# Attention units of all query tiles in every RWKV chunk, and the samples' cached values in four column quarters

## The edit

The units are put in another order: every chunk now holds eight units of one head pair r = c, two of each query tile, in the order of query tiles 3, 3, 2, 1, 2, 1, 0, 0. As units of all query tiles add to `oT` before their compressed branch is there, `oT` is cleared first, and `block_out` adds where it copied.

The samples' cached values change sides. The weights are now 32 probability columns (four samples times eight heads), the 128 value columns of one sample move, and sample k of four writes the partitions 32k to 32k + 31 of a bank `ob_rows`, a column quarter of TensorE. Only the sample's own 8 rows of each quarter are wanted: the bank is copied to SBUF, and two products with the 0/1 matrix `own_rows` (128 x 32) pick and transpose them into `od`.

```diff
@@ (POOL, ahead of all)
+            for k in range(4):
+                eng.tensor_copy(own_rows[:, k * NH:(k + 1) * NH], ident[:, k * 40:k * 40 + NH])\
+                    .then_inc(pl.done, pl.tick())
+            eng.wait_ge(*pl.latest())
...
+        UNITS = [(qt, r, v) for r in range(R) for qt, v in ((3, 0), (3, 1), (2, 0), (1, 0), (2, 1), (1, 1), (0, 0), (0, 1))]
...
@@ (PE)
-                for b in range(NB):
+                if v == 0:
+                    ob = open_("ob_rows")
+                for half in range(2):
                     for t in range(2):
-                        last = v == 1 and b == NB - 1 and t == 1
-                        mm(od[:, b * NH:(b + 1) * NH], cache[:, v, 2 * b + t, P:2 * P], ptb[:, v, t * 64 + b * NH:t * 64 + (b + 1) * NH], start=False, stop=True, skip_group_check=True)\
-                            .then_inc(pe.done, pe.tick(*(["od"] if last else [])))
+                        for k in range(4):
+                            mm(ob[k * 32:(k + 1) * 32, half * P:(half + 1) * P], ptb[:, v, t * 64 + half * 32:t * 64 + (half + 1) * 32], cache[:, v, 2 * (4 * half + k) + t, P:2 * P], start=(v == 0 and half == 0 and t == 0), stop=(v == 1 and t == 1), tile_position=(0, k * 32), skip_group_check=True)\
+                                .then_inc(pe.done, pe.tick("ob_rows"))
+            eng.wait_ge(*at("ob_kept"))
+            for half in range(2):
+                mm(od[:, half * 32:(half + 1) * 32], ptb[:, 2, half * P:(half + 1) * P], own_rows[:, :], start=False, stop=True, skip_group_check=True)\
+                    .then_inc(pe.done, pe.tick("od"))
 
             pe.stage("weave")
-            units = [(qt, r, v) for qt in range(QT) for r in range(R) for v in range(2)]
+            units = UNITS
...
@@ (ACT)
+            eng.wait_ge(*at("ob_rows"))
+            eng.activation(ptb[:, 2, 0:2 * P], bank("ob_rows")[:, 0:2 * P], ACT.Copy)\
+                .then_inc(ac.done, ac.tick("ob_kept", ("free", "ob_rows")))
...
             def exp_unit(i):
-                n = (i // 8 + 1) * P
+                n = (UNITS[i][0] + 1) * P
...
@@ (DVE)
             def block_out(qt):
                 eng.wait_ge(*at(f"ob{qt}"))
-                cp(oT[:, 0:R, qt * P:(qt + 1) * P], bank(f"ob{qt}").rearrange("p (r n) -> p r n", r=R))\
+                mixed = oT[:, 0:R, qt * P:(qt + 1) * P]
+                tt(mixed, mixed, bank(f"ob{qt}").rearrange("p (r n) -> p r n", r=R), ALU.add)\
                     .then_inc(v_.done, v_.tick(("free", f"ob{qt}")))
...
+            eng.memset(oT[:, 0:R, 0:T], 0.0)\
+                .then_inc(v_.done, v_.tick())
```

More of the change, by code:

```diff
@@ L146, in build @@
         identc = sb("identc", [P, HD])
+        own_rows = sb("own_rows", [P, 32])
         cmp_keep = sb("cmp_keep", [P, QT, NCP])
@@ L1909, in _ @@
             ac.stage("rwkv")
-            eng.wait_ge(*at(f"mixed{QT - 1}"))
+            eng.wait_ge(*at("mixed"))
             eng.wait_ge(*at("wkt"))
@@ L2381, in max_unit @@
             def max_unit(i):
-                qt, r0 = i // 8, 2 * (i % 2)
+                qt, r0 = UNITS[i][0], 2 * (i % 2)
                 eng.wait_ge(*at(f"s{i}"))
@@ L2393, in share_unit @@
             def share_unit(i):
-                qt, u = divmod(i, 8)
-                r, v = u // 2, u % 2
+                qt, r, v = UNITS[i]
                 eng.wait_ge(*at(f"p{i}g1"))
@@ L2404, in out_unit @@
             def out_unit(i):
-                qt, r = i // 8, i % 8 // 2
+                qt, r, _ = UNITS[i]
                 mixed = oT[:, r, qt * P:(qt + 1) * P]
@@ L2411, in out_unit @@
                 tt(mixed, mixed, part[:, i % 2, :], ALU.add)\
-                    .then_inc(v_.done, v_.tick(f"mixed{qt}"))
+                    .then_inc(v_.done, v_.tick("mixed"))
             def block_out(qt):
                 eng.wait_ge(*at(f"ob{qt}"))
-                cp(oT[:, 0:R, qt * P:(qt + 1) * P], bank(f"ob{qt}").rearrange("p (r n) -> p r n", r=R))\
+                mixed = oT[:, 0:R, qt * P:(qt + 1) * P]
+                tt(mixed, mixed, bank(f"ob{qt}").rearrange("p (r n) -> p r n", r=R), ALU.add)\
                     .then_inc(v_.done, v_.tick(("free", f"ob{qt}")))
```

## The program it belongs to

```python
# attention: three branches, summed by gates (sel: v = 0, win: v = 1)
s_s = jnp.einsum('bcgrd,bcgkd->bcgrk', q_c, k_g)
p_s = masked_softmax(s_s, m_s)
o_s = jnp.einsum('bcgrk,bcgkd->bcgrd', p_s.astype(v_g.dtype), v_g)
s_w = jnp.einsum('bcgrd,bkgd->bcgrk', q_c, k_w)
p_w = masked_softmax(s_w, m_w)
o_w = jnp.einsum('bcgrk,bkgd->bcgrd', p_w.astype(v_w.dtype), v_w)
return g_c[..., 0:1] * o_c + g_c[..., 1:2] * o_s + g_c[..., 2:3] * o_w
...
# RWKV: a recurrence over the tokens
def step(S, inp):
    r_t, w_t, k_t, v_t, a_t, b_t = inp
    sa = jnp.einsum('bhij,bhj->bhi', S, a_t)
    S = S * w_t[:, :, None, :] + sa[..., None] * b_t[:, :, None, :] + v_t[..., None] * k_t[:, :, None, :]
    return S, jnp.einsum('bhij,bhj->bhi', S, r_t)
```

## Where the time went without the edit

| | before |
|---|---|
| median of 3 runs | 1143.71 us (1143.32 to 1145.54) |
| the profiled execution | 1145.06 us, span 1143.2 us |
| mean granted TensorE clock | 0.921 |
| TensorE busy in the span | 1027.2 us (90%) |
| VectorE / ScalarE busy | 583.7 us (51%) / 390.1 us (34%) |
| samples' cached values (L1104) | first start 307.7 us, last 323.8 us |
| last DVE step before chunk 0, 1, 3 (L2477) | starts at 343.81, 412.44, 534.92 us |
| last values of the woven stage (L1159) | 591.64 us, lasting 1.11 us |

### Its profile

One profiled execution on the slowest core, in us unless ns is written; L12 is line 12 of the kernel. 1 busy time (PEld: TensorE's weight loads), 2 busy tenths in 40 slices (PEclk: granted clock), 3 DMA queues, 4 the chain that ended last, 5 costly groups with the idle time before them and its releaser, 6 DMA issues.

```text
span 1143.2 us, 21441 instructions
## 1 busy us (share of the span) xinstructions
PE 1027.2 (90%) x9148; PEld 935.2 (82%) x9148; DVE 583.7 (51%) x919; ACT 390.1 (34%) x753; POOL 226.8 (20%) x286
## 2 busy tenths in 40 slices
PE   5968899997887979999885999999999999999986
PEld 5957898875675766767563999999999999999886
DVE  5338767437147568575559455444344532231273
ACT  5324434233323234454552334223222321220531
POOL 8588651271014013000000230000000000010200
PEclk9978999989675588999996899999999999999988
DMA  7512344551020011100050222323232313322211
GB/s 214 132 42 75 113 148 142 178 163 49 1 83 2 1 38 40 38 3 2 2 116 0 88 80 89 96 83 103 79 107 76 111 65 101 102 95 81 74 38 75
DMA packets 85874, 89.39 MB, mean 78 GB/s; under 512 B 12302, under 2 KB 81108, under 8 KB 84884
## 3 DMA queue, kind: packets, MB, share of 16 engines
q1 hardware_dynamic: 78740, 65.21, 19.0%
q0 software_dynamic: 5872, 16.49, 4.5%
q10 hardware_dynamic: 1168, 6.32, 1.4%
HBM read 78.72 MB, written 11.37 MB: 79 GB/s over the span
## 4 chain that ended last, share of the span: by engine, by line
PE 72%; DVE 15%; issue 4%; POOL 4%; ACT 3%; POOLq 1%; ACTq 0%; DVEq 0%
PE psum L882 45%; PE psum L779 5%; PE psum L914 4%; PE psum L1115 2%; PE psum L1007 2%; DVE arena L2390 1%; PE psum L1186 1%; PE psum L1466 1%; PE psum L1104 1%; PE psum L1250 1%; PE psum L1159 1%; DVE w_lo L2020 1%; ACT arena L1805 1%; DVE arena L2496 1%; PE psum L1125 1%
## 5 line engine op out<-in xcount | busy, mean ns | idle before, releaser
L882 PE MATMUL psum<-x_hi,w_hi 128*128 128x260 f32 x832 | 235.6, 283 | 5.9 <-DVE w_lo L2020 5.9
L882 PE MATMUL psum<-x_lo,w_hi 128*128 128x260 f32 x832 | 236.4, 284 | 0.0
L882 PE MATMUL psum<-x_hi,w_lo 128*128 128x260 f32 x832 | 236.1, 284 | 0.0
L882 PEld LDWEIGHTS psum<-x_hi,w_hi 128*128 128x128 f32 x832 | 157.9, 190 | 6.4 <-DVE w_lo L2020 6.3
L882 PEld LDWEIGHTS psum<-x_hi,w_lo 128*128 128x128 f32 x832 | 157.5, 189 | 0.0
L882 PEld LDWEIGHTS psum<-x_lo,w_hi 128*128 128x128 f32 x832 | 156.9, 189 | 0.1
L2020 DVE TENSOR_TENSOR w_lo<-ring,w_hi 128x2048 fp32r<-128x2048 f32 (+1 forms) x42 | 94.1, 2241 | 112.9 <-ACT w_hi L1510 112.9
L1510 ACT ACTIVATE w_hi<-ring 128x2048 fp32r<-128x2048 f32 (+1 forms) x42 | 78.3, 1865 | 111.6 <-PE psum L882 109.0
L779 PE MATMUL psum<-ident,arena 128*128 128x128 f32 (+3 forms) x492 | 90.5, 323 | 23.3 <-ACT arena L1805 6.5
L882 PE MATMUL psum<-act_lo,w_hi 128*128 128x260 f32 x352 | 99.7, 283 | 0.0
L882 PE MATMUL psum<-act_hi,w_lo 128*128 128x260 f32 x352 | 99.4, 282 | 0.0
(11 more groups left out here) (415 smaller groups left out, 2132.4 us busy)
## 6 DMA issues: line engine op xcount, KB each, us to landing
ring<-in_w_gate SPq DMA_DIRECT2D x11, 1024.0 KB, 5.3
ring<-in_w_up SPq DMA_DIRECT2D x11, 1024.0 KB, 5.3
ring<-in_w_down SPq DMA_DIRECT2D x8, 1024.0 KB, 5.0
ring<-in_w_in SPq DMA_DIRECT2D x12, 512.0 KB, 5.5
rwkv_factors<-arena ACTq DMA_DIRECT2D x4, 1024.0 KB, 6.6
ring<-in_cmp_w SPq DMA_DIRECT2D x4, 1024.0 KB, 5.6
ring<-in_w_ple_gate SPq DMA_DIRECT2D x4, 1024.0 KB, 5.0
ring<-in_w_in SPq DMA_DIRECT2D x3, 1056.0 KB, 5.3
```

The lines of the kernel that those rows point to most:

```text
L882: mm(pss[h][:, 0:hi - lo], w[:, k, j * P:(j + 1) * P], x[:, k0 + k, lo:hi], start=(start and k == 0 and i == 0), stop=(stop and last))\
```

## Timing with the edit

The kernel now needs 0.64% less time.

| | before | after |
|---|---|---|
| median | 1144.08 us (1142.47 to 1145.54, 9 runs) | 1136.9 us (1131.44 to 1140.91, 9 runs) |
| ratio | | 0.9936, 95% interval 0.9923 to 0.9949 |
| the profiled execution | 1145.06 us, span 1143.2 us | 1131.44 us, span 1129.6 us |
| mean granted TensorE clock | 0.921 | 0.941 |

The kernel became 7.2 us (0.6%) faster. It also became less even: its runs spread over 9.5 us, those of before over 3.1 us.

The account below looks back on a forecast made before the run. TensorE was taken to bound the stretch changed; cached values -7, chunk 3 -9, chunk 2 -3, chunk 0 +4, chunk 1 -4, clearing and adding +2 sum to -17 us, to 1127 us, 1111 to 1140 eight times in ten.

Parts of the forecast that it names:

- The samples' cached values, forecast -7 us: Samples' cached-value products, 13.8 us on the path: column quarters take 4 to 6 us plus 2 us tail, 7 us less.
- Chunk 0 +4 us and chunk 1 -4 us: Attention chunks 0 and 1: 12 more tiles lengthen chunk 0 by 4 us; an earlier full clock shortens chunk 1 by 4.
- Chunk 2, forecast -3 us: Attention chunk 2: the new unit order makes it about 3 us shorter, in the same way as chunk 3.
- Chunk 3, forecast -9 us: Attention chunk 3: from 32 tiles to 20, its last three slots from 12 to 4, 8 to 9 us less.
- The clearing and the adding, forecast +2 us: Output tile: clearing it and adding instead of copying put back 2 us.

## Review

### Why the prediction was right on the quarters and wrong on the order

The prediction was 1127 us, 17 us less; measured were 1136.9 us against 1144.08 us, 7.2 us less. The direction was right and the time lies in the range of 1111 to 1140 us, but the size was missed by more than half. The main cause of the measured outcome: the column quarters for the samples' cached values bring all of it, and the new order of the attention units nothing. With the quarters alone the kernel took 1136.83 us against 1143.98 us, with the order alone 1144.1 us.

**The samples' cached values, forecast -7 us: held.** (The forecast speaks of 64 products; they are 32, each counted as two instructions, and its sum of 13.8 us is right.) In the old form weight loads of 128 columns filled the time: TensorE's weight-load row is busy for 6.90 of the 6.92 us that 32 instructions with 8 moving columns took. With 32 weight columns in four quarters, 32 instructions took 1.94 us at the same granted clock of 0.50, and the stretch with its copy and its selecting products became 8.5 us shorter. TensorE was alone on the path there, so the gain reached the end. The Trainium skill ("TensorEngine Tiling (Array Packing)", section "When to Use Tiling") proposes this very swap of the two operands with column tiling for a narrow moving side; the trace agrees, with 0.061 us per instruction against 0.216 us.

For the rest: a tile is one unit's work on 128 keys, and each chunk has eight slots with one attention unit each. A slot is taken here from VectorE's reciprocal for its unit to that for the next unit, so the scores, the maximum and the exponentials of the next unit end in it, and prices per tile of a slot are rough.

**Chunk 0 +4 us and chunk 1 -4 us, forecast as a balance: this is the step that failed, on chunk 1 above all.** The prediction priced a tile at TensorE's 0.8 us wherever it stands, and expected that more work in chunk 0 would bring the full clock into all of chunk 1, so that chunk 1 would be shorter in spite of four more tiles. It became 2.7 us longer in both traces of the changed kernel. Its slots 0, 1 and 2 before, and then after (from:to, length, busy us and instructions of TensorE's matmuls, its weight loads, VectorE, ScalarE and GpSimd, granted clock, DMA share, GB/s):

```profile
416.35:425.50 9.15, 6.59 (x85) 4.79 (x85) 5.87 (x10) 3.48 (x12) 2.54 (x2) 0.63 0.01 2
425.50:434.38 8.88, 7.51 (x91) 5.52 (x93) 6.56 (x10) 3.00 (x10) 8.57 (x5) 0.57 0.01 2
434.38:441.19 6.81, 6.73 (x95) 4.35 (x93) 5.88 (x12) 2.69 (x10) 2.28 (x1) 0.81 0.02 4
...
408.31:419.06 10.75, 6.86 (x98) 4.51 (x97) 6.41 (x9) 4.58 (x12) 2.54 (x2) 0.84 0.01 2
419.06:430.37 11.31, 9.09 (x108) 6.40 (x108) 7.65 (x9) 4.14 (x11) 10.79 (x5) 0.70 0.01 1
430.37:435.31 4.94, 4.81 (x93) 3.68 (x93) 4.01 (x11) 2.28 (x9) 0.00 (x0) 1.00 0.00 2
```

Slots 0 and 1 have four tiles more and took 4.0 us more, at 0.84 and 0.70 and not at the full clock, with TensorE idle for 6.1 of their 22.1 us. Slot 2 reached 1.00 and won 1.9 us. Slots 3 to 7 had run at 1.00 in the kernel before already, so the clock had nothing to give there. Chunk 0 came out better than its +4: 66.7 us in one trace and 71.0 us in the other, against 68.6 us. Its clock rose from 0.65 to 0.87 and 0.81.

**Chunk 2, forecast -3 us: missed.** It lost 4 of 24 tiles and only 0.6 us. Its first two slots have two tiles more and grew from 12.0 to 13.8 us, slot 0 at a clock of 0.61 where it was 0.75. The other six slots have six tiles less and became only 2.9 us shorter, 0.5 us per tile in place of 0.8. Slot 7 shows one reason: its unit shrank from three tiles to one, and the slot took 7.66 us in place of 7.41 us. Over all traces the length of slot 7 in chunks 0 to 2 goes by the unit that follows, whose scores, maximum and exponentials fall into it: 6.33 us ahead of a unit of one tile (its own unit had four), 6.84 us ahead of two, 6.92 us ahead of three, and 7.41 to 7.66 us ahead of four.

**Chunk 3, forecast -9 us: right mechanism, too large.** It lost 12 of 32 tiles and 6.6 us, 58.2 to 51.6 us. All twelve tiles left slots 2 to 7 and gave 7.8 us, 0.65 us each. The first two slots hold the same units of four tiles in both kernels and still grew by 1.2 us. Slot 7 of chunk 2 and slot 0 of chunk 3 before, and then after:

```profile
532.24:539.65 7.41, 6.00 (x109) 4.11 (x108) 6.63 (x14) 3.23 (x9) 0.00 (x0) 1.00 0.00 0
539.65:545.95 6.30, 5.29 (x98) 3.66 (x97) 3.36 (x8) 3.53 (x11) 0.00 (x0) 1.00 0.01 3
...
525.27:532.93 7.66, 5.59 (x98) 3.85 (x99) 6.63 (x15) 2.70 (x9) 0.00 (x0) 0.94 0.01 2
532.93:541.15 8.22, 8.09 (x100) 5.20 (x98) 3.43 (x8) 3.74 (x11) 0.00 (x0) 0.64 0.01 2
```

Slot 0 ran at 1.00 before and at 0.64 after, where TensorE was busy for 8.09 of its 8.22 us. From TensorE's timeline after:

```profile
529.83 0.66 PE L785 MATMUL psum<-ident,arena 128*128 128x128 f32 x4
532.28 1.12 PE L785 MATMUL psum<-ident,arena 128*128 128x128 f32 x4 [1.79 <-ACT arena L1820]
...
535.79 2.08 PE L1127 MATMUL psum<-arena 64*128 64x512 f32 x4
537.80 1.58 PE L1171 MATMUL psum<-arena 128*64 128x128 f32 x16
...
543.90 1.09 PE L1171 MATMUL psum<-arena 128*64 128x128 f32 x16
```

At the end of chunk 2, with its own unit of one tile done, TensorE idled 1.79 us for an exponential of the next unit (1.12 us in the kernel before). For a unit of four tiles VectorE's maximum takes 1.22 us and each of ScalarE's two exponentials 0.69 us, one behind the other. Behind the gap the values of one unit of four tiles took 1.58 us, and those of the next one, the same 16 instructions, 1.09 us some 6 us later.

**The first slots in sum.** The first two slots of the four chunks grew from 60.2 to 72.2 us, by 12.0 us. Twelve more tiles in chunks 0 to 2 come with 10.8 us of it, 0.9 us per tile; the 1.2 us of chunk 3 came without a tile more. With the light units put first, 24 tiles fewer in these slots, they took 50.7 us, again 0.9 us per tile. So a tile cost there about what the prediction had said. Beside chunk 1, what it got wrong is the return: the tiles taken out of the later slots of chunks 2 and 3 gave 0.5 and 0.65 us each, and the clock gave chunk 1 1.9 us in one slot.

**The clearing and the adding, forecast +2 us: right for the clearing, but a term is missing.** The work between the samples' attention and chunk 0 grew by 3.8 us in one trace and 4.8 us in the other. With the quarters alone, without the clearing of the output tile, it took 19.9 us; with the clearing and a light unit first 22.1 us, 2.2 us more. In the changed kernel the first unit there has four tiles, and it took 23.6 us. Its timeline shows that unit's maximum at 1.22 us where it was 0.42 us, and twenty transpositions at 4.32 us where they were 2.37 us, over a stretch whose clock fell from 0.82 to 0.71.

**What the forecast could not hold: the spread.** The order alone ran between 1138.6 and 1150.0 us, four runs of ten at 1148.4 us or more with a mean clock of 0.924 and six at 1144.3 us or less with 0.930 to 0.934. In the traces the largest single difference is slot 3 of chunk 0 or 1, which held the same work at either clock level or between: 10.80 us at 1.00 and 15.75 us at 0.61 in chunk 0, 9.08 us at 1.00 and 14.03 us at 0.58 in chunk 1. The fastest execution of the changed kernel had both slots at the full clock. In its trace the order won 6.4 us in the chunks and lost 3.8 us ahead of them, 2.6 us won in all; in the second trace it won 2.2 us and lost 4.8 us, 2.6 us lost in all. The medians lie between: the order alone came to nothing.

Two explanations of the order's missing gain did not hold. Moving the light units to the front made the first slots 21.5 us shorter, but the kernel took 1139.2 us: TensorE then ran at 0.57 and 0.52 in slot 3 of chunks 0 and 1, which cost 9.9 us more there than in the fastest execution of the changed kernel and 4.9 us more than in a slower one. And GpSimd's sweep over the samples' states, beside which the heavy units now stand, is not the reason either: leaving most of it out saved 8.4 us in the new order and 9.2 us in the old one. Without the sweep slots 0 and 1 of chunks 0 and 1 are still 4.0 and 3.3 us longer in the new order, where they are 4.9 and 4.0 us longer with it. Why slot 3 gets the full clock in one execution and about half of it in another is open. Part of the spread lies elsewhere too: the quarters alone, in the old order, ran between 1134.3 and 1140.9 us, and the samples' attention, ahead of which the change adds only four small copies on GpSimd, began anywhere between 302.0 and 306.3 us.

### What to carry to other kernels

When moving work between stages to balance them, price it slot by slot, and both ways: here a tile cost 0.9 us in the first slots of a chunk and gave back 0.5 to 0.65 us in the later ones, where a slot's length can go by the maximum and the exponentials of the unit that follows. The change of order also changed the granted clock (0.65 to 0.87 in chunk 0, 1.00 to 0.93 in chunk 3), and with it the same slot took 9.08 or 14.03 us; take more than one trace and compare medians before a stage's gain is believed. Products with a few moving columns through a full set of weights can be worth swapping into column quarters, even at four times the useful work: here that was the whole gain.

### What the runs showed of the hardware that was not expected

- Column quarters overlap although all four use all 128 rows: 32 instructions of 128 moving columns at a clock of 0.50 took 1.94 us, 0.061 us each. Products of 128 moving columns outside of quarters (the values of the units, 64 weight columns) are at the same clock 0.107 us apart: 12 of them took 1.55 us and 8 took 1.12 us in the kernel with the new order and the cached values as before, in windows of clock 0.50.

```profile
446.77 1.55 PE L1160 MATMUL psum<-arena 128*64 128x128 f32 x12
460.06 1.12 PE L1160 MATMUL psum<-arena 128*64 128x128 f32 x8
```

- A VectorE operation with both inputs in SBUF was stretched while GpSimd worked beside it, and one with an input from PSUM was not. From the timeline after, chunk 0 (the first L2511 row is one without GpSimd beside it):

```profile
339.36 0.43 DVE L2511 TENSOR_TENSOR arena<-arena,identc 128x256 f32<-128x256 f32 x1
...
348.30 2.34 POOL L683 TENSOR_TENSOR ring<-ring 128x1024 f32<-128x1024 f32 x1 [31.71 <-DVE ring L2590]
348.58 2.33 DVE L2511 TENSOR_TENSOR arena<-arena,identc 128x256 f32<-128x256 f32 x1
...
355.19 1.90 POOL L691 TENSOR_TENSOR ring<-ring 128x1024 f32<-128x1024 f32 x1
355.86 0.43 DVE L2402 TENSOR_TENSOR psum<-psum,causal 128x256 f32<-128x256 f32 x1 [3.04 <-PE psum L1127]
```

  L2511, with both inputs in SBUF, took 2.33 us beside GpSimd in place of 0.43 us. L2402, with one input in PSUM, took 0.43 us within a GpSimd operation, as it did without one (0.43 us at 344.75 us). Leaving out ten of fourteen such GpSimd operations was worth 8 to 9 us in either order, part of it by the clock of slot 3. The Trainium skill ("SBUF — State Buffer", section "Who interferes with whom") says that a VectorE instruction with two SBUF inputs contends with a GpSimd instruction that reads SBUF; the trace agrees, with these rows.
- The same slot (3 of chunk 1) with the same instructions took 9.08 us or 14.03 us, by the clock it was granted (1.00 or 0.58); the slots ahead of it held the same units in both cases.
